# A twelfth weight slot in two expert layers, and another order and shape for the compressed attention of the block behind them

**Trace summary.** One profiled execution on the slowest core, in us unless ns is written; L12 is line 12 of the kernel. 1 busy time (PEld: TensorE's weight loads), 2 busy tenths in 40 slices (PEclk: granted clock), 3 DMA queues, 4 the chain that ended last, 5 costly groups with the idle time before them and its releaser, 6 DMA issues. The chain is left out here.

```text
span 2001.1 us, 21319 instructions
## 1 busy us (share of the span) xinstructions
PE 1712.3 (86%) x9240; PEld 1123.6 (56%) x9240; DVE 547.9 (27%) x1130; ACT 342.1 (17%) x733; POOL 0.2 (0%) x4
## 2 busy tenths in 40 slices
PE   9999976676666999998565756699999999999999
PEld 8788531122222878873122312168888877888744
DVE  4853210010000675421000100037473333210000
ACT  2241200000000313211000000012341434110000
POOL 0000000000000000000000000000000000000000
PEclk9999998887888999999897888799999999999999
DMA  9446899999999734479999999973434332344341
GB/s 373 167 172 240 352 428 427 428 426 428 428 426 427 305 136 173 171 309 428 427 429 427 426 428 427 427 301 145 141 127 152 109 112 87 127 152 150 145 168 63
DMA packets 40466, 561.00 MB, mean 280 GB/s; under 512 B 4624, under 2 KB 4752, under 8 KB 5904
## 3 DMA queue, kind: packets, MB, share of 16 engines
q1 hardware_dynamic: 40368, 559.57, 69.0%
HBM read 558.50 MB, written 1.05 MB: 280 GB/s over the span
## 5 line engine op out<-in xcount | busy, mean ns | idle before, releaser
L1702 PE MATMUL ps<-late,ring 128*128 128x256 f32 (+1 forms) x1312 | 289.8, 382 | 0.6 <-DVE b_sc L2328 0.6
L1702 PEld LDWEIGHTS ps<-late,ring 128*128 128x128 f32 (+1 forms) x1312 | 246.8, 189 | 42.3 <-issue 4.5
L1260 PE MATMUL ps<-ring,hB 128*32 128x512 f32 x1088 | 163.1, 729 | 96.0 <-DMA ring<-in_stream 96.0
L580 PE MATMUL ps<-late,ring 128*128 128x256 f32 x1088 | 239.5, 380 | 0.0
L580 PEld LDWEIGHTS ps<-late,ring 128*128 128x128 f32 x1088 | 205.6, 190 | 31.1 <-issue 3.7
L1260 PE MATMUL ps<-l_extra,hB 128*32 128x512 f32 x800 | 112.9, 685 | 51.8 <-DMA l_extra<-in_stream 49.9
L1260 PEld LDWEIGHTS ps<-ring,hB 128*32 128x32 f32 x1088 | 35.0, 121 | 209.0 <-issue 132.7
L1272 PE MATMUL ps<-ring,l_work 128*32 128x512 f32 x608 | 85.7, 695 | 52.5 <-DMA ring<-in_stream 45.8
L1964 PE MATMUL ps<-ring 128*128 128x512 f32 x256 | 110.0, 592 | 0.0
L1369 DVE TENSOR_TENSOR l_work<-ps,l_work 128x512 f32<-128x512 f32 x16 | 11.1, 692 | 347.0 <-ACT l_work L1344 347.0
L1018 DVE SCALAR_TENSOR_TENSOR l_extra<-l_extra,lpar 128x256 f32<-128x256 f32 x232 | 102.1, 482 | 3.6
(11 more groups left out here) (333 smaller groups left out, 1791.4 us busy)
## 6 DMA issues: line engine op xcount, KB each, us to landing
ring<-in_stream SPq DMA_DIRECT2D x166, 2048.0 KB, 37.5
l_extra<-in_stream SPq DMA_DIRECT2D x70, 2048.0 KB, 48.8
late<-in_stream SPq DMA_DIRECT2D x16, 2048.0 KB, 49.5
ring<-in_stream SPq DMA_DIRECT2D x6, 1792.0 KB, 13.9
ring<-in_stream SPq DMA_DIRECT2D x4, 1344.0 KB, 7.7
ring<-in_stream SPq DMA_DIRECT2D x2, 1764.0 KB, 9.3
ring<-in_stream SPq DMA_DIRECT2D x2, 1024.0 KB, 8.1
l_extra<-in_stream SPq DMA_DIRECT2D x2, 1024.0 KB, 48.8
```

What stands on the lines that cost most here:

```text
L580: mm = self.nc.tensor.matmul(out[:, m * T:(m + 1) * T], w[:, k, c * P:(c + 1) * P], src[:, k, :], start=(k == 0), stop=(k == kc - 1))
L1260: mm = nc.tensor.matmul(out[js, :], x_slots[:, c, js], w[:, 0, j * D + at:j * D + at + FF], start=(c == 0), stop=(c == DC - 1))
L1702: mm = nc.tensor.matmul(out[0:width, m * T:(m + 1) * T], w[:, k, (c0 + m) * width:(c0 + m + 1) * width], src[:, k, :], start=(k == 0), sto ...
```

**Starting point.**

| | before |
|---|---|
| time, median of 3 runs | 2004.35 us (2002.51 to 2007.73) |
| profiled execution: its time / span | 2002.88 us / 2001.1 us |
| TensorE busy | 1712.3 us, 86% of the span |
| VectorE busy / ScalarE busy | 547.9 us / 342.1 us |
| read from HBM | 558.50 MB, mean 280 GB/s |
| granted TensorE clock, mean | 0.942 |

**Task.**

```python
for i in range(2):                                   # the layers
    h = rms_norm(x, norm_mix[i]); z = h @ w_in[i]    # q, k, v, conv, gates
    y_a = dilated_mixture_attention(rope(q), rope(k), v) @ w_attn_out[i]
    y_b = conformer_conv(cu, cg, ...) @ w_conv_out[i] + b_conv_out[i]
    x = x + (sigmoid(ga) * y_a + sigmoid(gb) * y_b) @ w_out[i]
    x = x + hier_moe(rms_norm(x, norm_ffn[i]), ...)  # 32 experts, 2 of them for a token
    x = x + sigmoid(rms_norm(x, norm_ple[i]) @ w_ple_gate[i]) * (p[i] @ w_ple_proj[i])
x = rms_norm(x, norm_final)
# the second block
xn = rms_norm(x, norm_mix_2); split = xn @ w_in_2    # recurrent part, q, three k/v pairs, gates
def compress(z, pe, w1, w2):                         # 15 blocks of 32 tokens, stride 16, 4 groups
    flat = blocks(z) + pe                            # (group, block) x 2048
    return gelu(flat @ w1) @ w2                      # 2048 -> 256 -> 64
kc = rms_norm(compress(k_c, ...)); vc = compress(v_c, ...)
p_c = masked_softmax(q @ kc.T + bias)                # 16 heads x 256 tokens x 15 blocks
o = g0 * (p_c @ vc) + g1 * o_selected + g2 * o_window
h = x + (sigmoid(g_a) * (y_rnn @ proj_a) + sigmoid(g_b) * (o @ proj_b)) @ w_out_2
out = h + relu(rms_norm(h) @ w_mlp_in) ** 2 @ w_mlp_out
```

**Modification.** The layers get a twelfth slot (`extra` grows from 4 to 5 slabs). The space comes from smaller buffers: `work` shrinks from 4096 to 2560 columns, the parameters of a layer are loaded again for each layer in place of standing there for both, tables used by attention alone lie in a slot (and are loaded twice), `p` comes with the slab of `w_ple_proj`, `put` has one buffer in place of two, the gated `pick` is made in place, and `hid_slots` and `hidT` lie in `y_slots`. In the second block the first matrix of the compression becomes the moving operand and the tokens the stationary one, K in columns 0 to 59 and V in 64 to 123 of one bank, and the result is turned by two transposes; the compressed scores of both heads of a pair come from one matmul with a K that is padded with zeros; `compressed()` stands behind the first scores, and gate bank 3 ahead of the first `values`.

```diff
-RING, EXTRA = 6, 4
+RING, EXTRA = 6, 5
...
-        cycle = [RING + 3] + cycle[:3] + [RING + 1, cycle[3], RING + 2, RING] + cycle[4:] + [LATE]
-        guard = {RING + 1: s.first[l, "y_a"], RING + 2: s.first[l, "y_b"], RING: s.first[l, "w_out"]}
+        cycle = [RING + 3] + cycle[:3] + [RING + 1, RING + 4, cycle[3], RING + 2, RING] + cycle[4:] + [LATE]
+        guard = {RING + 1: s.first[l, "y_a"], RING + 4: s.first[l, "y_a"], RING + 2: s.first[l, "y_b"], RING: s.first[l, "w_out"]}
...
-                s.add((l, "ple"), [cycle[m % CYCLE]], P, PLE // P, D, m0 + MOE_SLABS)
+                s.add((l, "ple"), [cycle[m % CYCLE]], P, 1, PLE // P * (D + T), m0 + MOE_SLABS)
...
-        work = sb("work", [P, 4096])
+        work = sb("work", [P, 2560])
...
-        self.S, self.E, self.PT = (work[:, 768 * i:768 * i + 768].rearrange(three, c=2) for i in range(3))
+        self.S, self.E, self.PT = (extra[:, 4, 768 * i:768 * i + 768].rearrange(three, c=2) for i in range(3))
...
-        self.pick_gate = work[:, 2304:2560].rearrange("p (t j s) -> p t j s", t=TT, j=QUAD)
-        self.put = [work[:, 2560 + T * i:2816 + T * i] for i in range(2)]
-        self.hid_slots = work[:, 3072:3584]
-        self.hidT = work[:, 3584:4096].rearrange(three, c=FC)
+        self.put = work[:, 2304:2304 + T]
...
+        self.hid_slots = self.y_slots[:, 0:FF]
+        self.hidT = self.y_slots[:, FF:2 * FF].rearrange(three, c=FC)
... (moe_tensor)
-                if c == 6 and q == q0:
+                if c == (6 if q == q0 else 3):
                     turn_put(n)
...
                 for piece in range(4):
                     gather(n + 1, piece)
-                turn_put(n + 1)
... (moe_vector)
-            if q < q1 - 1:
-                self.choose(dve, q + 1, n + 1)
-                self.choose_gate(dve, q + 1, n + 1)
+            if q:
+                self.choose_gate(dve, q, n)
             if q > q0:
                 for b in range(4):
                     self.add_part(dve, 4 * (n - 1) + b)
+            if q < q1 - 1:
+                self.choose(dve, q + 1, n + 1)
... (second block, TensorE)
-            for n, stage in enumerate(("hid_k", "hid_v")):
-                w = store.wait(pe, S_OF[stage])
-                out = claim(stage, 0)
-                pe.wait_ge(zb_ready, KVG * (n + 1))
-                for f in range(2):
-                    for j in range(16):
-                        mm = nc.tensor.matmul(out[:, f * NB:(f + 1) * NB], w[:, j, f * P:(f + 1) * P],
-                                              ZB[n][:, j].rearrange("p g c -> p (g c)"), start=(j == 0), stop=(j == 15))
+            w_k, w_v = (store.wait(pe, S_OF[stage]) for stage in ("hid_k", "hid_v"))
+            out = claim("hid", 0)
+            pe.wait_ge(zb_ready, 2 * KVG)
+            for j in range(16):
+                for n, (w, at) in enumerate(((w_k, 0), (w_v, V_AT))):
+                    mm = nc.tensor.matmul(out[at:at + NB, 0:PHI], ZB[n][:, j].rearrange("p g c -> p (g c)"), w[:, j, :],
+                                          start=(j == 0), stop=(j == 15))
... (the matmuls of gn stay here; those of kc2, vc2 and the mean of kc move into compressed())
+            for f in range(2):
+                mm = nc.tensor.transpose(out[:, f * P:f * P + V_END], hid_t[0:V_END, f * P:(f + 1) * P], ident[0:V_END, 0:V_END])
... (cmp_scores)
                     for j in range(PAIRS):
-                        i = j // HPG
-                        for h in range(2):
-                            mm = nc.tensor.matmul(outs[h][:, j * NCMP:(j + 1) * NCMP], qn[half(h), j, t * P:(t + 1) * P],
-                                                  kcn[half(h), i * NCMP:(i + 1) * NCMP], start=True, stop=True)
+                        mm = nc.tensor.matmul(out[:, 2 * j * NCMP:(2 * j + 2) * NCMP], qn[:, j, t * P:(t + 1) * P],
+                                              kz[:, j // HPG].rearrange("p h c -> p (h c)"), start=True, stop=True)
...
             scores(0)
+            compressed()
             gate_bank("ga", 0)
             pe.wait_ge(normed["kc"], 1)
             cmp_scores()
...
             cmp_turn()
+            gate_bank("ga", 3)
...
             values(0)
-            gate_bank("ga", 3)
             prob_t(1)
... (SyncE of the layers)
+                else:
+                    inputs.load(sp, layer)
```

More of the change, by code:

```diff
@@ L85 @@
 C_COLS = C_EPS + 2
+R_COS, R_SIN, R_MASK = 0, T, 2 * T
+R_COLS = R_MASK + 3 * P
 def constants():
@@ L111, in constants, with attention_tables, compressed_tables @@
     c[:, C_EPS + 1] = HD * EPS
+    return c
+def attention_tables():
+    c = np.zeros((P, R_COLS), np.float32)
+    for n, off in enumerate((0, P, 0)):
+        d = off + np.arange(P)[:, None] - np.arange(P)[None, :]
+        count = sum(((d >= 0) & (d % dil == 0) & (d <= win)).astype(np.float32) for win, dil in DILATED)
+        c[:, R_MASK + n * P:R_MASK + (n + 1) * P] = np.where(count > 0, np.log(np.maximum(count, 1)), NEG)
+    inv = np.power(np.float32(10000.0), -np.arange(0, HD, 2, dtype=np.float32) / np.float32(HD))
+    ang = (np.arange(T, dtype=np.float32)[:, None] * inv[None, :]).T.astype(np.float32)
+    for q in range(4):
+        c[32 * q:32 * q + 32, R_COS:R_COS + T] = np.cos(ang)
+        c[32 * q:32 * q + 32, R_SIN:R_SIN + T] = np.sin(ang) * (-1 if q % 2 == 0 else 1)
+    return c
+def compressed_tables():
+    c = np.zeros((P, P + TT * NCMP), np.float32)
+    for h in range(2):
+        c[HD * h:HD * h + HD, HD * h:HD * h + HD] = 1.0 / HD
+    ends = np.arange(NCMP) * STRIDE + CMP - 1
+    for t in range(TT):
+        c[:, P + t * NCMP:P + (t + 1) * NCMP] = ends[None, :] <= (t * P + np.arange(P))[:, None]
     return c
@@ L136, in rel_tables @@
     return pair, comp
-L_COL, L_TAP = {}, 44
-for _at, _n in zip((0, 8, 12, 16, 20, 28, 36), ("norm_mix", "b_dw", "ln_conv_g", "ln_conv_b", "b_conv_out", "norm_ffn", "norm_ple")):
+L_COL, L_TAP = {}, 28
+for _at, _n in zip((0, 4, 8, 12, 20), ("b_dw", "ln_conv_g", "ln_conv_b", "b_conv_out", "norm_ffn")):
     L_COL[_n] = _at
+E_COL = {}
+for _l in range(DEPTH):
+    E_COL["norm_mix", _l], E_COL["norm_ple", _l] = 2 * DC * _l, 2 * DC * _l + DC
+E_COL["norm_final"], E_COL["norm_mix_2"] = 2 * DC * DEPTH, 2 * DC * DEPTH + DC
+E_COLS = 2 * DC * (DEPTH + 1)
 L_ROUTE = L_TAP + CC * TAPS
@@ L151 @@
 B_CMP = B_GN + DC * 3 * H2
-B_COLS = B_CMP + TT * H2 * NCMP
+B_HEAD = B_CMP + TT * H2 * NCMP
+B_SEEN = B_HEAD + P
+B_COLS = B_SEEN + TT * NCMP
 B_EARLY = B_W2K
@@ L184, in layer_parameters, with edge_parameters @@
         out.append(np.concatenate(cols, axis=1))
-    return np.concatenate(out, axis=1).astype(np.float32)
+    return np.stack(out).astype(np.float32)
+def edge_parameters(a):
+    cols = [columns(a[n][l]) for l in range(DEPTH) for n in ("norm_mix", "norm_ple")]
+    return np.concatenate(cols + [columns(a["norm_final"]), columns(a["norm_mix_2"])], axis=1).astype(np.float32)
 def second_parameters(a):
@@ L325, in weight_stream @@
         slabs.extend(both)
-        put(chunked(np.asarray(a["w_ple_proj"][l])))
+        put(np.concatenate([chunked(np.asarray(a["w_ple_proj"][l])).reshape(P, -1), columns_of_rows(np.asarray(a["p"][l, 0]))], axis=1))
         cols(np.asarray(a["w_ple_gate"][l]), 0, count=2)
@@ L493, in __init__ @@
         self.y_slots = flat_b[:, DC * P:2 * DC * P]
+        self.hid_slots = self.y_slots[:, 0:FF]
+        self.hidT = self.y_slots[:, FF:2 * FF].rearrange(three, c=FC)
         self.hid, self.silu = (flat_b[:, FC * T * i:FC * T * (i + 1)].rearrange(three, c=FC) for i in range(2))
-        self.idle = self.put[0]
+        self.idle = self.put
         self.banks = {}
@@ L523, in param, with edge, tap @@
     def param(self, layer, name, c):
[L524 to L528, removed]
+        if (name, layer) in E_COL:
+            return self.edge((name, layer), c)
+        return self.lpar[:, L_COL[name] + c:L_COL[name] + c + 1]
+    def edge(self, name, c):
+        return self.edges[:, E_COL[name] + c:E_COL[name] + c + 1]
+    def tap(self, c, k):
+        at = L_TAP + c * TAPS + k
         return self.lpar[:, at:at + 1]
@@ L936, in front_scalar @@
         self.warm(step, ACT.Sqrt)
+        inputs.wait_layer(act, layer)
         act.wait_ge(filled["ln_var"], 1)
@@ L969, in soft_scalars, with front_vector @@
         return (self.small[:, 0].rearrange("p (a b) -> p a b", a=2), self.small[:, 1].rearrange("p (a b) -> p a b", a=2))
-    def front_vector(self, dve, step, layer, n0):
+    def front_vector(self, dve, step, layer, n0, inputs):
         nc, vec = self.nc, self.nc.vector
@@ L986, in front_vector @@
             vec.scalar_tensor_tensor(hA[:, c, :], xT[:, c, :], param(layer, "norm_mix", c), self.rstd, ALU.mult, ALU.mult).then_inc(self.normed, 1)
-        step(vec.tensor_tensor(self.cos_r, const[:, C_COS:C_COS + T], self.rstd, ALU.mult))
-        step(vec.tensor_tensor(self.sin_r, const[:, C_SIN:C_SIN + T], self.rstd, ALU.mult))
+        inputs.wait_layer(dve, layer)
```

(123 more changed lines are left out.)

137 lines of the change are left out of this document (58 added, 79 removed).

**Effect.** The edit saved 1.2% of the run time.

The changed kernel takes 1981.29 us (median of 4 runs, 1980.06 to 1983.66) against 2004.88 us before (median of 4 runs, 2002.51 to 2007.73). The ratio is 0.9884, 95% interval 0.987 to 0.9897, so it is 20.6 to 26.1 us faster. Its profiled execution took 1982.21 us. The two profiled executions differ by 20.7 us of span (2001.1 and 1980.4 us); the traces explain that difference. The medians differ by 2.9 us more (23.6 us): of the executions of each kernel, the one profiled before (2002.88 us) is among the shorter and the one after among the longer.

What follows compares the result with a forecast made beforehand. The prediction took the DMA to limit the experts and TensorE the second block. A net 7.4 us from two layers and about 7 us from the second block made 14 us together: 1990 us, range 1983 to 1998.

Steps and rivals of the forecast that it cites:

- the sum of the second block: Second block, limited by TensorE: 7 - 0.5 + 2.7 - 2, about 7 us saved.
- the allowance of 2 us: Second block: the compressed chain has less in front of it, so 2 us of new waiting were allowed.
- Twelfth slot: Experts: one more 2 MB slab arrives before they begin, up to 4.9 us per layer, net 3.7, 7.4 for two.
- the idle time from 200 to 210 us: Behind the attention: DMA share 0.49, 5.1 us idle, in which the extra slab could be fetched.
- The danger that was named: Shared buffers: TensorE releases slabs 1.5 us late in 16 quads, DMA stands still, 24 us back, 2014 us; slower 0.04.
- Compression turned round: Second block: 64 instructions of 256 columns in place of 128, about 7 us against 14.4, less 0.5 for two transposes.
- the 0.63 us that it named: Compression: time of a group of four such instructions, the time of two behind each other, so 64 take about 7 us.
- Joint scores: Second block: 64 instructions of 3.8 us halve, but two heads no longer run side by side; nothing saved.
- Gate bank 3: Second block: the bank ahead of the first values fills 2.7 us of waiting.

**Why the prediction was too small.**

The forecast was 1990 us, 14 us faster, range 1983 to 1998; measured were 1981.29 us, 23.6 us faster and 1.7 us below the range. The direction was right, and so were the mechanisms that were to save time. The step that failed is the sum of the second block. The forecast added up the turned compression and the moved gate bank, took off 2 us for new waiting of the compressed chain, and put the joint scores and the clock at nothing: 7.2 us. The profiled executions show 12.9 (20.7 less 7.8 in the layers). The worst term is the allowance of 2 us, for which the forecast had no row: no new waiting came, and these 2 us alone are more than the 1.7 us by which the time lies below the range.

- **Twelfth slot: right, in its size partly by luck.** The forecast took one slab's transfer (4.9 us) per layer, less 1.2 us per layer for parameters and embedding inputs that now travel in the experts' full stretch, 7.4 us for both layers. The layers end 7.80 us earlier. With the twelfth slot taken out of the cycle and all else kept, they end 9.73 us later than with it, two transfers, and 1.93 us later than in the kernel before. In the first layer alone the slot gives 5.11 us and the rest costs 1.64. The second layer's end varies by 2.7 us among executions of kernels with the same layers, so a hit to within 0.4 us is luck. In the 50 us up to the last product of `w_out` the DMA moves 294 GB/s in place of 252, which is one slab of 2.1 MB more. It came earlier than the idle time from 200 to 210 us to which the forecast pointed (there the DMA share is 0.51, and was 0.49): most of it in the 20 us up to 187 us, where the share rose from 0.85 to 1.01. The gain is one transfer per layer and not one per slab: the experts stay limited by the DMA at 424 to 428 GB/s, and only what is on the chip before they begin saves time. The danger that was named, shared buffers that release slabs late and cost 24 us, did not come: with the shared buffers and eleven slots the layers lost 1.93 us in all.
- **Compression turned round: right.** Forecast were 7 us less 0.5 for two transposes; the group went from 14.40 to 7.12 us. With all steps of K issued ahead of those of V the same 64 instructions took 13.21 us. So 6.1 of 7.3 us come from K and V running side by side on the two halves of the columns, and 1.2 from the swap. The 7 us that the forecast gave the new group follow from the distance of the starts of such groups of four in the kernel before, 0.43 us (16 times that is 6.9 us), and not from the 0.63 us that it named, which run on into the next group. The transposes cost nothing in the end: the stretch from behind the first matrix to gate bank 0 is 0.39 us shorter, as a wait of 0.47 us in it went too.
- **Joint scores: right in the instructions, missed beside them.** The scores take 3.65 us (3.76 before). But VectorE has two additions in place of four behind them, and a wait of 0.65 us ahead of the next gate bank is gone; it came back when the scores were computed by head again, with 0.9 us in all. From gate bank 0 to gate bank 1 the changed kernel saves 1.03 us, and the forecast counted nothing.
- **Gate bank 3: right.** Forecast 2.7 us; with the bank put back alone the wait was 2.68 us again and the stretch 2.96 us longer.
- **New waiting: wrong.** The forecast allowed 2 us because the compressed chain has less work in front of it. None came: TensorE's waits from 1530 to 1760 us after are those of the turned probabilities for ScalarE's copies (0.4 us at most, 2.4 us in all, 2.6 before) and one of 0.5 us that was there before. Gate bank 0, 7.15 us, stands between the compressed keys and their scores, and TensorE does not wait behind it.
- **Clock: not in the forecast.** The bank behind the compressed scores took 10.12 us before and takes 8.84 us, 1.28 us less. In windows of 1 us the granted clock stands at 0.50 (1.2 GHz) for about 6 us of this bank before and for about 3.5 after, and half of the difference is about these 1.3 us. Nothing in the change aims at it, and why it came is open.

Of the 5.7 us by which the second block was undervalued, the allowance makes 2.0, the joint scores with the waits beside them 1.0, the clock 1.3, and the rest of the compression and of gate bank 3 about 1.4. The layers add 0.4. The forecast's terms make 14.6 us, and with these 6.1 the 20.7 us between the two profiled executions. The further 2.9 us of the median difference are not in these two executions; the layers vary by nearly as much among executions with the same code (2.7 us at the end of the second layer), and no stage is named for them.

The main cause of the measured 23.6 us is in two nearly equal halves, 15.1 of the 20.7 us that the profile shows. One is a slab per layer that is fetched in the DMA's idle time ahead of a stretch that the DMA limits: 7.8 us, and 9.7 us were lost without the slot. The other is a product that ran at the pace of its weight loads and was turned round so that two of them run side by side on the two halves of TensorE's columns: 7.3 us, and 6.1 us were lost when one half came behind the other. A gate bank put into a wait gives 3.0 us more.

**What to carry to other kernels.**

In a stretch that the DMA limits, one more buffer was worth one transfer per entry into the stretch here (9.7 us for two). That takes idle time of the DMA ahead of the stretch and a buffer that is free early enough for it; look for the idle time over the whole stage ahead, and subtract every byte that the space for the buffer makes travel in the full stretch. A matmul with few moving columns should be looked at from the other operand: turned round, two such products ran beside each other on TensorE's columns, but only when they were issued in turn (7.12 us against 13.21). Don't charge a general allowance for new waits: look in the trace for what covers the chain (here a bank of 7.15 us), and charge what is left.

**What the runs showed of the hardware.**

**The product with 60 moving columns ran at the pace of its weight loads.** A window inside the compression's first matrix in the kernel before (behind the 2.00 us of the window, the busy time of TensorE's matmuls, then of its weight loads):

```profile
1550.00:1552.00 2.00, 2.00 (x20) 2.00 (x20) 0.00 (x0) 0.00 (x0) 0.00 (x0) 1.00 1.01 434
```

The same inside the turned product of the changed kernel:

```profile
1540.00:1542.00 2.00, 2.00 (x22) 1.29 (x20) 0.00 (x0) 0.00 (x0) 0.00 (x0) 1.00 0.84 360
```

The weight loads were busy all the time (2.00 of 2.00 us) and no longer are (1.29); an instruction of 60 columns took 14.40 / 128 = 0.11 us, and one of 256 columns takes as much when two run side by side (7.12 / 64). That the weights and not the columns set this pace, two other groups of the changed kernel with weights of 128 by 128 show: their instructions take 0.12 us with 48 columns (3.77 us for 32) and 0.11 us with 30 (3.65 us for 32). By the page "TensorEngine Tiling (Array Packing)" of the Trainium skill, section "Key Properties", tiles work independently, weight loads and matmuls of different tiles at once. The trace agrees: the two halves take 7.12 us in turn, and 13.21 us when all of K is issued ahead of V.

**The clock behind the compressed scores.** The same 32 instructions of gate bank 1 stand behind the compressed scores in all these kernels; the granted clock is the last column but two. In the kernel before, two microseconds of the bank and the whole bank:

```profile
1580.00:1582.00 2.00, 2.00 (x7) 1.55 (x6) 1.97 (x4) 1.47 (x2) 0.00 (x0) 0.50 0.00 0
...
1578.80:1588.80 10.00, 9.98 (x33) 8.27 (x34) 6.11 (x17) 2.62 (x3) 0.00 (x0) 0.70 0.01 2
```

In the changed kernel, likewise:

```profile
1564.00:1566.00 2.00, 2.00 (x6) 1.61 (x5) 1.67 (x4) 1.97 (x4) 0.00 (x0) 0.50 0.00 0
...
1562.40:1571.10 8.70, 8.70 (x35) 7.28 (x35) 6.35 (x17) 6.88 (x13) 0.00 (x0) 0.80 0.00 0
```

In the changed kernel with the scores computed by head again:

```profile
1565.90:1574.70 8.80, 8.79 (x34) 7.38 (x35) 6.28 (x17) 5.87 (x9) 0.00 (x0) 0.81 0.00 0
```

In the changed kernel with all steps of K issued ahead of those of V:

```profile
1569.30:1576.30 7.00, 7.00 (x35) 6.13 (x35) 4.82 (x12) 6.84 (x13) 0.00 (x0) 1.00 0.00 0
```

TensorE runs the short instructions of the scores (15 or 30 columns) and then, in three of the four, falls to the lower level for a while: the bank takes 10.12, 8.84, 8.83 and 7.15 us. The form of the scores does not decide it, since by head the bank takes 8.83 us behind the same 15-column instructions as before (10.12 us); nor do the 30-column instructions bring it each time, since with K ahead of V the clock stays at 1.00 behind them. With the slot taken out, and with gate bank 3 put back, the bank took 8.84 us again. Each kernel has one trace, so whether one kernel keeps its value from execution to execution is not shown. What decides how long the clock stays low here is open; it is worth up to 3 us (10.12 against 7.15).
